# Root of the attention norm spread through DRAM instead of by a product, with another order of TensorE's work in the attention

**Profile.** One profiled execution on the slowest core, in us unless ns is written; L12 is line 12 of the kernel. 1 busy time (PEld: TensorE's weight loads), 2 busy tenths in 40 slices (PEclk: granted clock), 3 DMA queues, 4 the chain that ended last, 5 costly groups with the idle time before them and its releaser, 6 DMA issues.

```text
span 2317.1 us, 42449 instructions; the slowest of 8 cores (2303.5 to 2317.1 us)
## 1 busy us (share of the span) xinstructions
PE 2129.3 (92%) x15486; PEld 1027.5 (44%) x15486; DVE 1286.5 (56%) x1677; ACT 1043.3 (45%) x1389; POOL 408.3 (18%) x423
## 2 busy tenths in 40 slices
PE   2699799899999999999996998999989999999996
PEld 1345344444444545545543444444444344444442
DVE  1354688886474434444456435888864544344446
ACT  2354789798573111111142227999974611111124
POOL 1131455552200000000025231222130000000000
PEclk8899899999999999999997999999999999999998
DMA  9600433130812022022052005330026022202203
GB/s 180 150 37 19 92 84 84 48 66 29 235 71 55 1 55 55 1 41 39 4 164 85 1 1 109 83 66 31 29 102 195 14 42 55 50 6 42 41 1 146
DMA packets 27111, 151.07 MB, mean 65 GB/s; under 512 B 4248, under 2 KB 5792, under 8 KB 16544
## 3 DMA queue, kind: packets, MB, share of 16 engines
q0 software_dynamic: 14224, 73.93, 17.7%
q1 hardware_dynamic: 12688, 74.42, 9.0%
HBM read 204.30 MB, written 17.97 MB: 96 GB/s over the span
## 4 chain that ended last, share of the span: by engine, by line
PE 79%; DVE 6%; ACT 5%; issue 4%; DMA 4%; POOL 2%; DVEq 0%; ACTq 0%; SPq 0%; POOLq 0%
PE ps L955 26%; PE ps L971 13%; PE ps L705 10%; PE ps L685 6%; PE ps L932 4%; DMA arena<-xT 4%; PE ps L737 3%; PE ps L633 3%; PE ps L667 3%; ACT arena L1123 2%; PE ps L648 2%; PE ps L755 1%; PE ps L593 1%; PE ps L659 1%; DVE arena L1305 1%
## 5 line engine op out<-in xcount | busy, mean ns | idle before, releaser
L955 PE MATMUL ps<-arena 128*128 128x512 bf16 (+1 forms) x3168 | 661.3, 369 | 17.9 <-ACT arena L1241 10.8
L1123 ACT ACTIVATE arena<-ps 128x1024 bf16<-128x1024 f32 x580 | 555.5, 1026 | 71.7 <-PE ps L685 66.7
L955 PEld LDWEIGHTS ps<-arena 128*128 128x128 bf16 x3168 | 310.8, 98 | 359.2 <-issue 26.5
L1241 ACT ACTIVATE arena<-ps 128x512 f32<-128x512 f32 (+1 forms) x198 | 113.1, 574 | 777.9 <-PE ps L955 767.3
L1545 DVE TENSOR_TENSOR arena<-ps,arena 128x512 bf16<-128x512 f32 (+1 forms) x198 | 130.5, 661 | 493.4 <-PE ps L955 476.4
L705 PE MATMUL ps<-arena 64*128 64x512 bf16 x2296 | 348.0, 387 | 12.0 <-DVE arena L1448 7.0
L971 PE MATMUL ps<-arena 128*128 128x512 bf16 (+1 forms) x1584 | 335.5, 369 | 11.5 <-DVE arena L1561 11.5
L1442 DVE SCALAR_TENSOR_TENSOR arena<-arena,s_vT 128x1024 f32<-128x1024 bf16 x240 | 326.9, 1415 | 0.2
L1561 DVE SCALAR_TENSOR_TENSOR arena<-ps,s_modT,arena 128x512 f32<-128x512 f32 (+1 forms) x432 | 298.1, 718 | 43.3 <-PE ps L971 19.7
L685 PE MATMUL ps<-arena 64*128 64x256 bf16 x2320 | 226.6, 276 | 34.6 <-ACT arena L1123 20.7
L971 PEld LDWEIGHTS ps<-arena 128*128 128x128 bf16 x1584 | 155.2, 98 | 183.2 <-issue 15.9
(11 more groups left out here) (122 smaller groups left out, 1801.0 us busy)
## 6 DMA issues: line engine op xcount, KB each, us to landing
arena<-w_ada POOLq DMA_DIRECT2D x24, 1024.0 KB, 9.3
arena<-w_ffn POOLq DMA_DIRECT2D x24, 1024.0 KB, 15.1
arena<-rcp SPq DMA_DIRECT2D x34, 512.0 KB, 3.8
arena<-xT SPq DMA_DIRECT2D x8, 2048.0 KB, 20.2
arena<-w_in POOLq DMA_DIRECT2D x18, 512.0 KB, 31.8
arena<-w_ffn POOLq DMA_DIRECT2D x12, 768.0 KB, 10.9
arena<-dft SPq DMA_DIRECT2D x6, 1453.5 KB, 12.8
xs<-arena SPq DMA_DIRECT2D x4, 2048.0 KB, 7.1
```

What stands on the lines that cost most here:

```text
L955: ins = e.matmul(u.ap[:, 0:W], lhsT=wb[:, k, jj * 128:(jj + 1) * 128], rhs=h2T[:, k, t0:t0 + W], start=(k == 0), stop=(k == KD - 1))
L1123: e.activation(out=Ebufs[n_s % NE], in_=ps.pair(u.bank), func=AF.Exp, scale=0.125).then_inc(u.emptied, 1)
L1241: e.activation(out=sgs[n_u % 2][:, 0:W], in_=u.ap[:, 0:W], func=AF.Silu).then_inc(u.emptied, 1)
```

**Old kernel.**

- median of 3 runs: 2319.89 us (2318.99 to 2321.17)
- the profiled execution: 2318.65 us
- its span, slowest core: 2317.1 us
- TensorE busy (matmul): 2129.3 us, 92%
- VectorE busy: 1286.5 us, 56%
- ScalarE busy: 1043.3 us, 45%
- GpSimd busy: 408.3 us, 18%
- mean granted clock of TensorE, by core: 0.972 to 0.980

**Computes.**

```python
def diff_attention(q1, q2, k1, k2, v, lam):
    scale = ATTN_QK_DIM ** -0.5                       # 64 ** -0.5
    s1 = jnp.einsum('bhqd,bhkd->bhqk', q1, k1) * scale
    s2 = jnp.einsum('bhqd,bhkd->bhqk', q2, k2) * scale
    p = jax.nn.softmax(s1, axis=-1) - lam * jax.nn.softmax(s2, axis=-1)
    return jnp.einsum('bhqk,bhkv->bhqv', p, v)        # 4 heads, value width 128

def finish(o_attn, uf, uc):
    o = rms_norm(o_attn, subln_g) * (1.0 - lam_init)  # over the 128 values of a head
    yf = fourier_mix(uf, w_fourier)
    yc = conformer_conv(uc, conv_w, conv_b, ln_g, ln_b, w_conv_out)
    return jnp.concatenate([o, yf, yc], axis=-1) @ w_out
```

**Modification.** The root of a tile's norm, four rows of 128 numbers, is stored to DRAM and loaded back to all 128 partitions (`rs`, `rall`), where the four float32 products did the spreading; the last tile but one and the last tile of a layer sum their squares over all partitions with one product and take the root of 128x512 in the mixing stage. The steps behind a tile move: norm and root from 19 and 20 to 24 (the norm may go with a group of sums up to 3 steps earlier), the load (`SPREAD`) at 27, the last product from 23 to 33. Sums no longer follow the values of the same steps: four steps' sums go as soon as their exponentials are two steps old, in a step that begins no first half of values. They stand ahead of `PVB`, as do the pieces of the modulation, which move from steps 9 and 13 to 3 and 11.

```diff
-SLOT, S_COST, PV_COST, SUM_COST, TURN_COST = 10, 2, 2, 1, 2
-SCALE_AT, JOIN_AT, NORM_AT, ROOT_AT, ROOTB_AT, LAST_AT = 14, 15, 19, 20, 22, 23
-SUM_STEPS = 4
+SUM_STEPS, SUM_FROM = 4, 7
+SCALE_AT, JOIN_AT, NORM_AT, ROOT_AT, SPREAD_AT, LAST_AT = 14, 15, 24, 24, 27, 33
-MOD_AT, MODT_LATER = 9, 4
+MOD_AT, MODT_AT = 3, 11
...
     def emit(ev):
+        if ev[0] == "JOIN":
+            flush(("NORM", "ROOT", "SPREAD", "ROOTB", "LAST"), ev[1] - 2)
+        if ev[0] == "SPREAD":
+            flush(("LAST",), ev[1] - 1)
...
     def sums(n):
-        tn = open_sums[0][0]
-        now, later = open_sums[:n], open_sums[n:]
-        assert all(st[0] == tn for st in now)
+        now = [f[1] for f in unsummed[:n]]
+        assert all(st[0] == now[0][0] for st in now)
         out.append(("SUM", now))
+        del unsummed[:n]
+        for it in [it for it in pend if it[1][0] == "NORM" and it[0] <= 3][:1]:
+            pend.remove(it)
+            emit(it[1])
+
+    def take(tn):
+        flush(("SCALE", "JOIN"), tn - 2)
+        out.append(("TAKE", tn))
...
-        if half:
-            out.append(("PVB", list(half)))
-            cost += PV_COST * len(half)
-            open_sums.extend(half)
-            ends = half[-1][1] == len(tiles[half[-1][0]][2]) - 1
-            half, last_half = [], (k if ends else -9)
-        elif fifo and k > last_half + 1:
+        unsummed.append((k, st))
+        second, half, first_half = half, [], []
+        if not second and k > last_half + 1:
...
-        if ends:
-            sums(len(open_sums))
-        elif open_sums:
-            held = open_sums[0][1] == 0 and tn and ki < 7 and open_sums[0][0] == tn
-            if len(open_sums) >= SUM_STEPS and not held and cost < SLOT - TURN_COST:
-                sums(SUM_STEPS)
-        age()
+        ends = bool(second) and second[-1][1] == len(tiles[second[-1][0]][2]) - 1
+        u0 = unsummed[0][1]
+        nu = len(tiles[u0[0]][2])
+        due = [f for f in unsummed if f[0] <= k - LA and f[1][0] == u0[0]]
+        held = u0[1] == 0 and u0[0] == tn and tn and ki < SUM_FROM
+        if not ends and not held and ki < TB - 1 and len(due) >= SUM_STEPS and not first_half and nu > NCB:
+            sums(SUM_STEPS)
+        if ki == MODT_AT and turns:
+            emit(("MODT", turns.pop(0)))
+        if ki == MOD_AT and mods < MODS[l][1] and nu > NCB:
+            emit(("MOD", mods))
...
+        if second:
+            out.append(("PVB", second))
+            last_half = k if ends else -9
+            if ends:
+                sums(len([f for f in unsummed if f[1][0] == second[0][0]]))
+                take(second[-1][0])
+        if first_half:
+            out.append(("PVA", first_half))
+            half = first_half
+        age()
...
@@ mix_order
+        if i == 0:
+            out.extend([("NORM", tn - 1), ("ROOT", tn - 1)])
+        if i == 2:
+            out.append(("LAST", tn - 1))
...
@@ TensorE
-            def root_spread(tn, bank):
-                u = ps.open(("rb", l, tn), bank)
...
-                for g in range(4):
-                    ins = e.matmul(u.ap[:, g * 128:(g + 1) * 128], lhsT=cself[:, g, :], rhs=rsc, start=True, stop=True)
-                ins.then_inc(u.filled, 1)
+            def att_norm_all(tn, bank):
+                u = ps.open(("ss", l, tn), bank)
+                w.wait_ge(p_sq.sem, p_sq.after(n_tile(l, tn)))
+                w.wait_ge(u.emptied, u.before)
+                e.matmul(u.ap, lhsT=ones_bf, rhs=sqb[n_tile(l, tn) % 2], start=True, stop=True).then_inc(u.filled, 1)
...
@@ ScalarE
+            def att_root_all(tn):
...
+                e.activation(out=rall[:], in_=u.ap, func=AF.Ln, scale=1.0 / 128, bias=epsT[:, 0:1]).then_inc(u.emptied, 1)
+                w.wait_ge(u.emptied, u.after)
+                e.activation(out=rall[:], in_=rall[:], func=AF.Exp, scale=-0.5).then_inc(*a_rs.one())
...
@@ VectorE, the last product
-                u = ps[("rb", l, arg)]
-                w.wait_ge(u.filled, u.full)
-                e.scalar_tensor_tensor(out=mixT[:, 2 * p:2 * p + 2, q0:q0 + 256], in0=ofs[n_t % 2], scalar=gcol[:, l:l + 1], in1=u.ap.rearrange("p (a b) -> p a b", b=256), op0=ALU.mult, op1=ALU.mult).then_inc(u.emptied, 1)
+                if (l, arg) in n_spread:
+                    w.wait_ge(ld_rs.sem, ld_rs.after(n_spread[(l, arg)]))
+                else:
+                    w.wait_ge(a_rs.sem, a_rs.after(n_t))
+                e.scalar_tensor_tensor(out=mixT[:, 2 * p:2 * p + 2, q0:q0 + 256], in0=ofs[n_t % 2], scalar=gcol[:, l:l + 1], in1=rall[:].rearrange("p (a b) -> p a b", b=256), op0=ALU.mult, op1=ALU.mult).then_inc(*d_att.one())
...
@@ SyncE
+                if what == "ROOT":
+                    n_t, n_s = n_tile(l, arg), n_spread[(l, arg)]
+                    w.wait_ge(a_rs.sem, a_rs.after(n_t))
+                    if n_s >= 2:
+                        w.wait_ge(ld_rs.sem, ld_rs.after(n_s - 2))
+                    e.dma_start(out=rs_d[n_s % 2], in_=rsc[0:128:32, :]).then_inc(*st_rs.one())
+                elif what == "SPREAD":
+                    n_t, n_s = n_tile(l, arg), n_spread[(l, arg)]
+                    w.wait_ge(st_rs.sem, st_rs.after(n_s))
+                    if n_t:
+                        w.wait_ge(d_att.sem, d_att.after(n_t - 1))
+                    e.dma_start(out=rall[:], in_=rs_d[n_s % 2].rearrange("g q -> (g q)").partition_broadcast(128)).then_inc(*ld_rs.one())
```

More of the change, by code:

```diff
@@ L140, in att_order, with flush @@
 def att_order(l):
-    out, fifo, pend, mods, turns, taps, open_sums = [], [], [], MODS[l][0], [], 0, []
+    out, fifo, pend, mods, turns, taps, unsummed = [], [], [], MODS[l][0], [], 0, []
     steps, tiles = att_steps(l), att_tiles(l)
     half, last_half, ctx_taps = [], -9, 0
+    def flush(kinds, tn):
+        for it in [it for it in pend if it[1][0] in kinds and it[1][1] <= tn]:
+            if it in pend:
+                pend.remove(it)
+                emit(it[1])
     def emit(ev):
+        if ev[0] == "JOIN":
+            flush(("NORM", "ROOT", "SPREAD", "ROOTB", "LAST"), ev[1] - 2)
+        if ev[0] == "SPREAD":
+            flush(("LAST",), ev[1] - 1)
         if ev[0] in ("MOD", "MODT", "NORM", "ROOTB"):
@@ L155, in sums @@
     def sums(n):
-        tn = open_sums[0][0]
-        now, later = open_sums[:n], open_sums[n:]
-        assert all(st[0] == tn for st in now)
+        now = [f[1] for f in unsummed[:n]]
+        assert all(st[0] == now[0][0] for st in now)
         out.append(("SUM", now))
[L160 to L168, removed]
+        del unsummed[:n]
+        for it in [it for it in pend if it[1][0] == "NORM" and it[0] <= 3][:1]:
+            pend.remove(it)
+            emit(it[1])
+    def take(tn):
+        flush(("SCALE", "JOIN"), tn - 2)
+        out.append(("TAKE", tn))
+        if tn < len(tiles) - 1:
+            pend.extend([at, (what, tn)] for at, what in ((SCALE_AT, "SCALE"), (JOIN_AT, "JOIN"), (NORM_AT, "NORM"), (ROOT_AT, "ROOT"), (SPREAD_AT, "SPREAD"), (LAST_AT, "LAST")))
     def age():
@@ L181, in att_order @@
         fifo.append((k, st))
-        cost, ends = S_COST, False
-        if half:
-            out.append(("PVB", list(half)))
-            cost += PV_COST * len(half)
-            open_sums.extend(half)
-            ends = half[-1][1] == len(tiles[half[-1][0]][2]) - 1
-            half, last_half = [], (k if ends else -9)
-        elif fifo and k > last_half + 1:
-            first = fifo[0][1]
-            left = len(tiles[first[0]][2]) - first[1]
-            ready = [f for f in fifo if f[0] <= k - LA and f[1][0] == first[0]]
+        unsummed.append((k, st))
+        second, half, first_half = half, [], []
+        if not second and k > last_half + 1:
+            head = fifo[0][1]
+            left = len(tiles[head[0]][2]) - head[1]
+            ready = [f for f in fifo if f[0] <= k - LA and f[1][0] == head[0]]
             n = min(left, 3) if left <= 3 else min(len(ready), 3)
             if n >= 2 and len(ready) >= n:
-                half = [f[1] for f in fifo[:n]]
+                first_half = [f[1] for f in fifo[:n]]
                 del fifo[:n]
-                out.append(("PVA", list(half)))
-                cost += PV_COST * n
-        if ends:
-            sums(len(open_sums))
-        elif open_sums:
-            held = open_sums[0][1] == 0 and tn and ki < 7 and open_sums[0][0] == tn
-            if len(open_sums) >= SUM_STEPS and not held and cost < SLOT - TURN_COST:
-                sums(SUM_STEPS)
-        age()
-        if ki == MOD_AT + MODT_LATER and turns:
+        ends = bool(second) and second[-1][1] == len(tiles[second[-1][0]][2]) - 1
[6 more added lines that the diff above has]
+        if ki == MODT_AT and turns:
             emit(("MODT", turns.pop(0)))
-        if ki == MOD_AT and mods < MODS[l][1]:
+        if ki == MOD_AT and mods < MODS[l][1] and nu > NCB:
             emit(("MOD", mods))
@@ L219, in att_order @@
     out.append(("PV", [f[1] for f in fifo]))
-    open_sums.extend(f[1] for f in fifo)
```

(69 more changed lines are left out.)

**Outcome.** Slower: a run takes 1.3% more time than it did.

The kernel became slower: 2349.4 us (median of 4, 2346.34 to 2353.82) against 2320.26 us, a ratio of 1.0126 (1.011 to 1.0142). The profiled execution took 2350.07 us, its slowest core 2348.5 us. In some executions the cores of one half of the chip ran at a lower granted clock and took longer; the ratios leave these executions out, and no view is of such a core.

What follows compares the result with a forecast made beforehand. Neither ScalarE nor TensorE was taken to bound the attention throughout; closable gaps were capped at ScalarE's 66.7 us idle for scores. The terms 35 + 10 - 4 - 3 = 38 us gave 2282 us, range 2265 to 2300.

Steps and rivals of the forecast that it cites:

- the trip through memory should hide: Root's load in attention: a similar load of reciprocals lands in 3.8 us; the last product comes six steps after issue.
- The strongest way to the other side: Root's load lands late under weight traffic, VectorE empties banks late, 32 tiles each lose 1.5 us net: 2330 us; slower 0.04.
- The removed product: Float32 product spreading the root ahead of the next scores on TensorE: 1.09 us a tile, 35 us gained over 32 tiles.
- half of the gap at a tile's end: Half of ScalarE's 0.67 us gap after products of values, sums and norm: 32 x 0.33 = 10 us gained.
- bursts: Some bursts of two halves of values and sums on TensorE still starve ScalarE: 3 us taken off.
- The floor of 17.6 us: ScalarE's eighteen exponentials and root per attention tile; at most 1.7 us a tile, 54 us in all, can be gained.
- The layers' ends: A wider root on ScalarE and its waits at each layer's end: perhaps 2 us each, 4 us lost.

**Why the prediction was wrong.**

38 us of gain were forecast, 2282 us in a range of 2265 to 2300 us; the kernel took 2349.4 us, 29 us more than before.

**The main cause.** Large loads of weights are now issued where two small trips through DRAM are under way. The modulation's piece moved from step 9 to step 3, and with it the issue of the next 1 MB of weights, from 4.4 to 6.9 us behind the store of the reciprocals to between 4.0 us ahead of it and 1.8 us behind it; the 2 MB of output weights moved in the same way; and the root now makes a trip of its own. VectorE waits 45.3 us for reciprocals (13.9 us before) and 43.5 us for the root, and since it works in order it copies the output out of PSUM late: TensorE's products of values waited 61.9 us for that copy, 7.0 us before. With each of the 14 pieces cut to an eighth of its bytes and nothing moved the kernel took 2308 to 2309 us. With only the issue of the weights, pieces and output weights, held to step 12, behind most of the root's loads, it took 0.9981 (0.9966 to 0.9996) of the time before; held to step 9, just ahead of that load, it took 1.0123 (1.0103 to 1.0144). With weights where the change puts them and no trip for the root it took 1.0003 (0.9992 to 1.0014): the loss needs both.

Where it arises, from the length of each tile (one store of the reciprocals to the next), added up by kind of tile, in us, mean of the eight cores:

| tiles | before | changed | pieces cut to an eighth | weights held to step 12 | no trip for the root |
|---|---|---|---|---|---|
| 10 with a piece of weights under way | 192.5 | 211.2 | 181.7 | 191.7 | 198.1 |
| 2 next to a context tile, also with a piece | 40.3 | 53.6 | 44.6 | 51.0 | 41.7 |
| 2 with the output weights under way | 38.5 | 52.4 | 50.8 | 39.4 | 45.5 |
| the other 18 | 326.9 | 309.8 | 309.5 | 308.7 | 312.5 |

The rows name the tiles by what the changed kernel does in them. The other 18 gain 17 us, and 14 tiles lose 46 us.

**The step that failed: "the trip through memory should hide".** It took 3.8 us, the median landing of a similar load, as the price of the trip, and set it against six steps of about 1 us. The landing was about right: on the slowest core the root's loads landed in 3.2 us (median; 3.0 to 6.5 us). Wrong were the time in hand and what stands ahead of the load. VectorE is not bound to TensorE's steps: even on a quiet path it came to the last product 3.3 us after the load was issued, and the trip hid with 0.1 us to spare. And the load can go out only when a store has landed: the store and load of the reciprocals and the store and load of the root follow one another on SyncE's queue. On the quiet path the root's load went out 4.9 us behind the store of the reciprocals. With 1 MB under way it went out 9.9 us behind, since the 4 KB store took 6.5 us instead of 1.7 us and the root's store 2.9 us; it landed 3.9 us later, and VectorE had been waiting for 2.2 us, after 2.3 us for the reciprocals. The kernel before had made its path quiet: its weights landed in 8 to 9 us, before the next store. The prediction never asked what the moved piece would trigger. Where the weights stand just ahead of the root's load, as with the hold at step 9, the load itself is stretched, to 8.4 to 10.6 us in nine tiles of one core.

**The strongest way to the other side was the right one in its outcome, and priced too low.** It named a late load under weight traffic, banks emptied late, and 2330 us, with 0.04 for slower. The mechanism from VectorE on is the one that came. It looked only at the root's load: the stores, and the trip of the reciprocals, met the weights too. With no trip for the root, VectorE still waited 41.5 us for reciprocals, and the kernel only equalled the one before. Its sum is unclear as well: 1.5 us more lost than gained in each of 32 tiles is 48 us, or 2368 us; 2330 us comes out if the 48 us are set against the 38 us of gain.

**The gain itself was right where the path is quiet.** The removed product (35 us) and half of the gap at a tile's end (10 us), less bursts (3 us), made 42 us, 1.3 us in each of 32 tiles. Late in the second layer, where no weights move, the tile fell from 19.03 to 17.84 us, by 1.2 us. The floor of 17.6 us, from the exponentials and the root on ScalarE, was nearly reached.

**The layers' ends were mis-sized.** They were priced at 4 us of loss. On one core the stretch from the last scores to the first product of the output projection went from 56.5 to 55.7 us and from 55.9 to 54.2 us: a gain of 2.5 us in all.

**Not in the sum at all:** the 2 MB load of the output weights. It is issued once a layer, in the first layer 0.4 us behind a store of reciprocals: that tile lasted 28.87 us (before, 19.16 us), and TensorE stood idle for 10.59 us. In the second layer it went out 2.3 us ahead of the store; the scaling then waited 8.85 us and TensorE 8.74 us in a tile of 26.23 us (before, 19.38 us). The two tiles make up 14 of the 46 us in the table.

**What stays open.** Why the cores of one run differ by 31 us with the weights held to step 12. In the same tile, ahead of any weights of their own, the store of the root took 2.2 us on the fast core and 4.4 us on the slow one; it stood behind the load of the reciprocals on the same queue, which landed in 3.7 us and 5.5 us. Traffic of other cores could do that; no run took it away. Next to a context tile two roots make their trips one behind the other through one buffer: these tiles lasted 25 to 26 us with the weights held to step 12, 22 us with the pieces cut, and 21 us with no trip for the root, so the trip is what costs there; why the two trips are so slow was not tried. The granted clock is a rival that no run separates: over the first layer's attention it was 0.91 on the slowest core, 0.96 before. In the tile of 28.87 us TensorE stood idle for 10.59 us and the granted clock was 0.50, the level of 1.2 GHz, from 557.2 to 570.9 us; the six products of values behind that wait took 1.46 us, and 0.82 us at full clock. So part of the loss may be products slowed after a wait, and not the wait itself.

**What to carry to other kernels.**

A trip through DRAM is a store, its landing, and a load, behind whatever the same queue still has to do; price all of it. A median landing time belongs to the timetable in which it was measured: before adding a small trip or moving work that frees a buffer, write down when each large load is issued, and look where the small ones fall. Moving a product moves the refill of its buffer with it; a wait on a later event holds the refill without touching the order. A trip through DRAM whose consumer stands in an in-order engine ahead of the work that empties PSUM needs slack for its worst landing, not for its median, and that slack is counted in the time at which this engine comes to the consumer, not in another engine's steps.

**What the runs showed of the hardware.**

A load of 256 KB issued 0.4 us behind 1 MB on another queue landed in 9.2 us, about when the megabyte did (9.4 us), and in 3.4 us when issued 1.8 us ahead of it. Between 380 and 384 us on the core where both were under way, the megabyte's queue moved 83 packets and 0.68 MB, the small load's queue 84 packets and 0.17 MB: one packet of 8 KB against one of 2 KB. Both loads have 128 data packets, so they end together; the number of packets sets the share, not the bytes. The Trainium skill, "DMA: Bandwidth & Descriptors", section "Queues, rings and completion order", says that each DMA engine takes turns between its queues, packet by packet; the trace agrees, with 83 packets against 84.

A store of 4 KB was followed by its dependent load after 1.7 us on a quiet path, and after 3.9 to 7.8 us in the ten tiles of the changed kernel's slowest core in which only a 1 MB piece was under way, the two next to a context tile left out. In the tile of 21.35 us the stretch was mostly a late start: the store was issued at 356.65 us, and from 356.7 to 361.8 us the megabyte's queue moved 80 packets and SyncE's queue none. Why the store's packets wait that long no run shows. The Trainium skill, "DMA: Bandwidth & Descriptors", section "Anatomy of one DMA — SWDGE (gpsimd) path", written for GpSimd's transfers, puts the fixed cost of one at about 2 us, most of it the receipt of the write; the quiet 1.7 us is near that, and the other figures show how far from fixed it is under load.
